# Two transformer blocks in one kernel: unread TensorE products taken out of the norms, the routing and the layer openings

### What does this kernel compute?

```python
def rms_norm(x, w):
    xf = x.astype(jnp.float32)
    y = xf * lax.rsqrt(jnp.mean(xf * xf, axis=-1, keepdims=True) + EPS)
    return (y * w.astype(jnp.float32)).astype(x.dtype)

def first_block(...):
    ...
    x = x + gt_m[:, None] * _rmsnorm(merged @ w_out[layer], g_mix_post[layer])
    h2 = _rmsnorm(x, g_ffn_pre[layer]) * (1.0 + sc_f[:, None]) + sh_f[:, None]
    ffn = _moe_ffn(h2, w_router[layer], ...)      # logits, top 4 of 32, gather, experts, scatter
    x = x + gt_f[:, None] * _rmsnorm(ffn, g_ffn_post[layer])
    return x

def second_block(x, ...):
    for layer in range(DEPTH_2):          # 2
        h = rms_norm(x, norm_mix_pre[layer])
        m = mixer_block(h, ...)
        x = x + rms_norm(m, norm_mix_post[layer]).astype(x.dtype)
        h = rms_norm(x, norm_ffn_pre[layer])
        f = swiglu(h, w_ffn_gate[layer], w_ffn_up[layer], w_ffn_down[layer])
        x = x + rms_norm(f, norm_ffn_post[layer]).astype(x.dtype)
    return x
```

### What was edited?

Every call of `keep` is taken out, and with them the helper. Waits, buffers, order and all other instructions stay.

```diff
@@ -1620,21 +1620,13 @@
                                      start=True, stop=True)
                 last.then_inc(n_row, 1)
 
-            def keep(n):
-
-                for _ in range(n):
-                    pe.matmul(bank[4][:, 0:T], K["ident"][:, :], K["tri"][:, :], start=True, stop=True)
-
             def norm(k):
 
-                keep(5)
                 for i in range(3):
                     sums(k, i, sq2, 2)
                 bands_turned(k)
                 last_sums(k, sq2)
-                keep(2)
                 rows_spread(k)
-                keep(2)
 
             for i in range(4):
                 b = open_bank(f"out{i}")
@@ -1728,7 +1719,6 @@
                                          selWT, start=True, stop=True)
                     last.then_inc(moe_sc, 1)
 
-            keep(6)
             pe.wait_ge(h2_split, 4)
             pe.wait_ge(moe_sel, 1)
             for q in range(4):
@@ -1837,7 +1827,6 @@
                                              stop=(c == DC - 1), skip_group_check=True)
                     last.then_inc(c_lin, 1)
 
-                keep(5 if L else 3)
                 wH, wL = split2("rq")
                 banks = opening2(("rq_0", "rq_1"), L, L * (2 * DC), wH, uH, uL)
                 for i in range(4):
@@ -2031,11 +2020,8 @@
                     out2(i)
                     if i in (1, 2):
                         sums(L * 4 + 4, i - 1, sq2, 2)
-                keep(1)
                 last_sums(L * 4 + 4, sq2)
-                keep(1)
                 rows_spread(L * 4 + 4)
-                keep(4)
 
                 wH, wL = split2("fg0")
                 banks = opening2(("fg_0", "fg_1"), L, L * (2 * DC) + DC, wH, vH, vL)
```

### What does the profiler show before the change?

The page is one execution under the profiler, slowest core; times in us unless marked ns, Lnnn a source line. Parts: engine busy times, 40 slices in busy tenths (PEclk is TensorE's granted clock), DMA queues, the critical chain, the costliest instruction groups (busy, mean ns, idle before and its releaser), DMA issues. The chain is left out here.

```text
span 2272.3 us, 31838 instructions
## 1 busy us (share of the span) xinstructions
PE 2144.7 (94%) x13702; PEld 1527.3 (67%) x13702; DVE 945.1 (42%) x1389; ACT 723.9 (32%) x973; POOL 17.5 (1%) x34
## 2 busy tenths in 40 slices
PE   8999999999898879988989899999999999999998
PEld 5787884333333333333333499999999999999998
DVE  5755664111111111111111286457645564575452
ACT  4234543111111101101111254544533545445342
POOL 0100000000000000000000000000000000000000
PEclk9999999999999999999999999999999999999999
DMA  9752264999999999999999834444345444443442
GB/s 390 285 185 93 89 249 202 427 428 428 427 427 428 428 426 428 427 428 424 429 428 427 377 122 182 153 149 186 149 149 204 155 180 157 174 152 149 186 186 75
DMA packets 50504, 624.07 MB, mean 275 GB/s; under 512 B 7488, under 2 KB 8576, under 8 KB 9536
## 3 DMA queue, kind: packets, MB, share of 16 engines
q1 hardware_dynamic: 45856, 603.79, 65.3%
q0 software_dynamic: 4224, 18.09, 2.4%
q10 hardware_dynamic: 288, 0.12, 0.0%
HBM read 620.92 MB, written 1.05 MB: 274 GB/s over the span
## 5 line engine op out<-in xcount | busy, mean ns | idle before, releaser
L1714 PE MATMUL bank<-ring,arenaA 128*64 128x512 f32 x3072 | 692.9, 600 | 39.8 <-DMA ring<-in_w_lin 27.0
L1714 PEld LDWEIGHTS bank<-ring,arenaA 128*64 128x64 f32 x3072 | 210.7, 138 | 462.8 <-issue 389.4
L2635 DVE TENSOR_TENSOR ring_rounded<-ring,ring_rounded 128x2048 fp32r<-128x2048 f32 (+1 forms) x156 | 337.1, 2204 | 112.4 <-ACT ring_rounded L1011 112.3
L1011 ACT ACTIVATE ring_rounded<-ring 128x2048 fp32r<-128x2048 f32 (+1 forms) x156 | 279.6, 1841 | 156.5 <-DMA ring<-in_w_ffn_down 51.2
L1807 PE MATMUL bank<-arena_rounded,ring_rounded 128*128 128x256 f32 x2496 | 305.8, 283 | 0.0
L1807 PEld LDWEIGHTS bank<-arena_rounded,ring_rounded 128*128 128x128 f32 x2496 | 299.4, 190 | 3.8 <-issue 3.3
L2597 DVE TENSOR_SCALAR arenaA<-bank 128x512 f32<-128x512 f32 x32 | 22.1, 692 | 500.1 <-PE bank L1714 499.9
L2065 PE MATMUL bank<-arena_rounded,ring_rounded 128*128 128x256 f32 x1920 | 229.0, 281 | 0.0
L2065 PEld LDWEIGHTS bank<-arena_rounded,ring_rounded 128*128 128x128 f32 x1920 | 228.6, 190 | 0.0
L1049 ACT ACTIVATE arenaA<-bank 128x512 f32<-128x512 f32 (+1 forms) x84 | 49.4, 590 | 231.4 <-PE bank L1807 142.2
L997 ACT ACTIVATE arenaA<-bank 128x512 f32<-128x512 f32 x32 | 19.1, 597 | 324.7 <-PE bank L1759 324.7
(11 more groups left out here) (376 smaller groups left out, 2109.4 us busy)
## 6 DMA issues: line engine op xcount, KB each, us to landing
ring<-in_w_lin SPq DMA_DIRECT2D x64, 2048.0 KB, 25.6
ring<-in_w_down SPq DMA_DIRECT2D x64, 2048.0 KB, 21.5
ring<-in_w_gate SPq DMA_DIRECT2D x64, 2048.0 KB, 23.2
ring<-in_w_in SPq DMA_DIRECT2D x34, 2048.0 KB, 7.5
ring<-in_w_ffn_gate SPq DMA_DIRECT2D x10, 2048.0 KB, 7.4
ring<-in_w_ffn_up SPq DMA_DIRECT2D x10, 2048.0 KB, 7.4
ring<-in_w_ffn_down SPq DMA_DIRECT2D x10, 2048.0 KB, 7.3
ring<-in_w_in SPq DMA_DIRECT2D x16, 1024.0 KB, 5.6
```

The source lines that it names most:

```text
L1011: act.activation(place2(name + "_hi", ringR)[:, a:b, :], place2(name)[:, a:b, :], ACT.Copy).then_inc(w_hi, 1)
L1714: last = pe.matmul(bank[b][k * SLOTS:(k + 1) * SLOTS, :], lhsT(c), slot(j)[:, c % 4, k * 512:(k + 1) * 512], start=False, stop=(c == DC - ...
L2635: dve.tensor_tensor(place2(name, ringR)[:, a:b, :], w[:, a:b, :], hi[:, a:b, :], ALU.subtract).then_inc(w_lo, 1)
```

### How fast was the old version?

| what | before |
|---|---|
| device time, median of 3 | 2272.26 us |
| profiled execution | 2274.08 us, span 2272.3 us |
| TensorE matmul busy | 2144.7 us, 94% of the span |
| TensorE weight load busy | 1527.3 us, 67% |
| VectorE busy | 945.1 us, 42% |
| ScalarE busy | 723.9 us, 32% |
| mean granted TensorE clock | 0.99 |
| expert stage, 400 to 1265 us | DMA share 1.01, 427 to 428 GB/s |

### What was expected?

Norm or routing chains through ScalarE and VectorE bound the time, then TensorE, or DMA in the experts' stage. Six slow stretches 10.2 us, minus 1 hidden, minus 2.7 gain, plus 1 for sums and spreads: +7.5, 2279.8 us, between 2272.5 and 2286.

### What happened to the run time?

Change in run time: +0.3%.

The kernel without the unread products takes 2277.95 us (median of 8 runs, 2277.14 to 2284.2) against 2272.78 us for the kernel before on the same chips (8 runs, 2268.88 to 2275.95). The ratio is 1.003, with a 95% interval of 1.0021 to 1.0038: slower, by 5.2 us in the medians. The forecast was 2279.8 us.

What follows compares the result with a forecast made beforehand.

Steps and rivals of the forecast that it cites:

- The direction: Whole kernel: slow useful products cost more than the waiting saved, 7.5 us slower; slower by over 0.2% had chance 0.70.
- The router's products and the gathering: Routing behind the first block: two of six slow stretches at the low clock, about 1.7 us lost in each.
- all sums and spreads together: The norms' sums and spreads of the root: 1 us more lost at the low clock.
- The second layer's opening and those of the two feed-forwards: Opening products there: three of the six slow stretches at the low clock, about 1.7 us lost in each.
- The gain: Waiting behind unread products in norms saved: about 1.5 us in norm 2, 0.4 in each of three others, about 2.7 us.
- The first layer's opening: Opening products behind the experts' norm: a slow stretch of about 1.7 us, about 1 us hidden by a wait of VectorE.
- The other side: Over the gaps the clock stays up as ahead of the gathering, and only the gain is left: 2269.5 us.

Runs made afterwards that it cites:

- the other 33 together: Kernel before without the unread products of the norm behind the experts, both layers' openings, norms ahead of both feed-forwards and last norms: 2274.78 us against 2272.48, ratio 1.0005.
- the first part as a whole: Kernel before without the 20 unread products in the norm ahead of the router, ahead of the count and the gathering: 2276.11 us against 2272.48, ratio 1.0018.

### Why was the prediction right, and where a step was wrong?

Main cause: without the unread products TensorE is nearly idle around the norms, the count and the gathering, its clock falls from 2.4 to 1.2 GHz, and useful products on the path run slow. In the profile the stretch from the last sums of the norm behind the first block's projection to the experts' first product went from 31.58 to 35.28 us, 3.70 us, with a granted clock of 0.54 over its norm (0.87 before) and 0.77 over its gathering (1.00 before). With the unread products left out there alone the kernel took 2276.1 us against 2272.5, so about 3.6 of the 5.2 us come from it (95% interval 2.0 to 6.4 us). That it is the clock and not an empty queue is shown by the kernel in which they stay, twice as many and one column wide: TensorE was busy ahead of the gathering, the clock was at 0.50, the gathering took 5.72 us instead of 4.04, and the kernel 2288.6 us.

- The direction, that the loss exceeds the gain: right, 2277.95 us with 2279.8 forecast, +5.2 us in the medians with +7.5 forecast.
- The router's products and the gathering were to lose a slow stretch of 1.7 us each, and all sums and spreads together 1 us. The total for this part is near, 3.70 us, but by luck, as its largest part fell elsewhere. The prediction took it that TensorE sets the pace again right behind a norm. Behind this one ScalarE sets it: it hands over the router's operands in eight chunks in 4.04 us, and the router's products took 3.97 us at a granted clock of 0.60, as long as at 1.00 before. At 0.50 throughout, with the norm's unread products alone left out, they took 4.41 us. So the 1.7 us booked for them were worth 0 to 0.44. The 2.46 us were lost ahead of them, in the norm's own small products: the twelve passes of the sums over the features took 3.41 us in one row, the last sums 1.84 us instead of 1.05, the two spreadings 1.23 and 1.22 us instead of 0.71 and 0.61. The gathering did pay, 1.24 us for the 1.7 booked. The experts' stage, whose transfers start when its first products free a slab, hid nothing of all this (934.54 us before, 934.72 after).

The router's products in the kernel before; then ScalarE's row that feeds them, and a window over them, in the kernel after:

```profile
346.31 3.97 PE L1670 MATMUL bank<-arenaA 128*32 128x256 f32 x16 [0.37 <-ACT arenaA L958]
```

```profile
345.54 4.04 ACT L958 ACTIVATE arenaA<-arenaA,mod,gpre 128x256 f32<-128x256 f32 x8 [1.97 <-DVE arenaA L2498]
```

```profile
346.29:350.19 3.90, 3.90 (x17) 1.38 (x17) 1.53 (x5) 3.29 (x7) 0.00 (x0) 0.60 0.00 0
```

- The second layer's opening and those of the two feed-forwards were to lose 1.7 us each, 5.1 in all. Too large: they lost 0.27, 0.30 and 1.54 us, 2.1 in all, and 0.32, 0.86 and 0.45 us with the first block's part left as it was. The clock did fall (0.50 to 0.54 over 3.4 and 5.9 us), but the first products there are fed chunk by chunk by ScalarE. Before, eight of them took 1.51 us and then 0.47 us were waited; the other 56 took 7.14 us, 0.1275 us each. Eight at that rate are 1.02 us, so 0.96 us of the start is waiting, and a slow stretch costs only what goes beyond it. As an estimate, 16 passes in 3.44 us are 1.40 us slow, less 0.96 is 0.44 (0.30 measured); 26 passes in 5.86 us are 2.54 us slow, less 0.96 is 1.58 (1.54 measured). This is the term that was mis-sized, by the same step: ScalarE, not TensorE, sets the pace just behind the norm.

The timeline of the first feed-forward's opening and the second's, first of the kernel before (the first one alone), then of the kernel after, and the clock over their slow part:

```profile
1588.15 1.51 PE L1827 MATMUL bank<-arena_rounded,ring_rounded 128*128 128x256 f32 x8
1590.13 7.14 PE L1827 MATMUL bank<-arena_rounded,ring_rounded 128*128 128x256 f32 x56 [0.47 <-ACT arena_rounded L1018]
```

```profile
1588.66 9.41 PE L1817 MATMUL bank<-arena_rounded,ring_rounded 128*128 128x256 f32 x64 [1.87 <-ACT arena_rounded L1018]
...
2066.74 10.67 PE L1817 MATMUL bank<-arena_rounded,ring_rounded 128*128 128x256 f32 x64 [1.87 <-ACT arena_rounded L1018]
```

```profile
1588.66:1592.10 3.44, 3.44 (x16) 3.21 (x17) 3.40 (x7) 2.24 (x6) 0.00 (x0) 0.54 0.36 152
2066.74:2072.60 5.86, 5.86 (x26) 5.64 (x27) 5.83 (x13) 4.66 (x11) 0.00 (x0) 0.50 0.24 101
```

- The gain was to be 2.7 us of waiting behind unread products, 1.5 of it in the norm behind the experts: four passes in 2.06 us against a root that is ready 0.55 us after the sums. Too large. The 0.55 us are those of another norm; in this one the root is ready 1.02 us after the sums. So the 2.06 us held the spreading back by 0.74 us only (2.82 us from the start of the last sums to that of the spreading, 2.08 without them), and the spreading itself took 1.06 us instead of 0.71, which is the clock and not the waiting. The two make the 1.1 us by which that norm with the first layer's opening got shorter (26.90 to 25.80 us). And the row at the low clock was taken for a wait of every execution: with the clock up the four passes take 1.11 us and hold nothing back. With all of its unread products in place the stretch took 26.55, 26.31 and 25.81 us in three other executions, so the gain is 0 to 1.1 us, 0.6 on the mean of the four. In the norm ahead of the router and at the end of each layer the root is ready after 0.55 us, and the gain is 0.26 us each (1.86 to 1.60 us from last sums to spreading), some 0.8 us in all. With the unread products between last sums and spreading alone left out the kernel took 2273.2 us, no difference.

The last sums and the spreading in the norm behind the experts, first of the kernel before, then of the kernel after:

```profile
1304.22 1.11 PE L1611 MATMUL bank<-ones,arenaA 128*128 128x1 f32 x8
...
1307.04 1.06 PE L1619 MATMUL bank<-k_ident,ncol 128*128 128x128 f32 x4
```

```profile
1305.62 1.05 PE L1611 MATMUL bank<-ones,arenaA 128*128 128x1 f32 x8
1307.70 0.71 PE L1619 MATMUL bank<-k_ident,ncol 128*128 128x128 f32 x4 [1.02 <-DVE ncol L2452]
```

- The first layer's opening was to lose 0.7 us behind that norm, 1.7 less 1 us hidden. It lost nothing: the clock was at 0.50 over the first 3.7 of the 10.31 us of its products, and the wait for VectorE behind them shrank from 1.65 to 0.52 us.
- So the errors went opposite ways and made the total good: some 3.7 us too much loss in the openings, up to 1.7 too much for the router's products and some 2 too little for the small products of the norm ahead of them, 1 to 2 us too much gain.
- The other side, a clock that stays up over these gaps, did not occur in the norm ahead of the router: all profiles without wide unread products there show it at half over its waits. In the norm behind the experts it did: without unread products the clock was at 1.00 from the first sums to the spreading (1303.05 to 1307.70 us) and fell only behind it.

The Trainium skill, on its page "TensorE: Matmul & The Clock Gate", section "What's actually happening", says that the number of slow products with which one and the same kernel begins differs from run to run. No run here is about a kernel's start, but the same holds inside this one: over the same products of the norm ahead of the router the clock fell at 335.6 us of the kernel before, and in another kernel with those products unchanged it was still at 1.00 up to 343.0 us, 7.5 us after the last sums, and at 0.52 over the next 7 us.

Open: single profiles of one code differ by up to 2.7 us in one stretch, so the shares of the places are sure only to that extent. Left out alone, the unread products of the norm ahead of the router made the median 2.2 us longer and those ahead of the count and the gathering 0.7 us, but both intervals include no difference, and so does that of the other 33 together (2.3 us), so that the times show a loss for the first part as a whole only. Also, the second layer's mixer was 0.57 us longer in the one profile after, and that wasn't traced further.

### What carries over to other kernels?

Unread products in the waits of a norm or of a routing can be worth their place when useful products on the path come right behind; here 53 of them, some 29 us of TensorE's time by the timeline, bought 5 us. Look for each place at what sets the pace just behind it: where the operands come chunk by chunk, or a wait for another engine follows, a slow stretch costs less than its length times one half, down to nothing. And before a slow row is booked as a gain of its removal, look at the granted clock of that row: it may be the luck of that execution.

### What did the runs show of the hardware?

- Products that wait for another engine lose little at the low clock: the router's sixteen passes, whose operands ScalarE hands over in 4.04 us, took 3.97 us at 1.00, 3.97 at 0.60 and 4.41 at 0.50.
- The clock falls at different moments in executions of the same instructions. Over a norm that has all its unread products the stretch to the experts' first product took 31.58 us in one profile and 34.29 in another, with the clock at 0.52 over the 7 us of the last sums and the spreading.
- With one-column products ahead of the gathering TensorE was busy for 5.12 of 5.12 us at a granted clock of 0.50, and 24 such passes took 5.26 us, 219 ns each, against 2.84 us for 12 wide ones at full clock.
- A product of few columns pays at the low clock too: the eight passes of the last sums, one column wide, took 1.84 us at 0.50 and 1.05 at 1.00. The same page of the Trainium skill, in the same section, says that the records of three kernels knew two ratios only, half and full; the windows here agree as far as they go, with 0.50 over 5.86 us in the second feed-forward's opening and 1.00 over the openings before; values between are means over a window.
